# A mixture-of-experts block: the sixth expert's weights are loaded without waiting for the first gathers of tokens

## The chip, the cores and the metric

The kernel runs on one core of a Trainium2 chip. The metric is the device time of one execution in microseconds (us). Before the change three runs took 529.69, 526.3 and 536.53 us, median 529.69.

## The reference, cut to what matters

The kernel computes one decoder block on 512 tokens of width 1024: a mixer (conditioning vector, convolution branch, gated spatial branch, output projection), then a two-level mixture of 32 SwiGLU experts, then a final norm. The part that the change touches is the mixture. Every token picks one of 4 groups and in it 2 of 8 experts:

```python
for e in range(N_EXPERTS):                                   # 32
    hid = jax.nn.silu(t @ w_gate[e]) * (t @ w_up[e])         # 1024 -> 256
    y = y + gates[:, e:e + 1] * (hid @ w_down[e])            # 256 -> 1024
```

`w_gate[e]`, `w_up[e]` and `w_down[e]` are 1 MiB each in float32, so the experts' weights are 96 MiB in all.

## The kernel before

Each engine has its own written-out program (a block for SP, POOL, ACT, DVE and PE); they meet only at semaphores. **The mixer** ends with the output projection (L1362) of four tiles of 128 tokens. As each tile's residual is added (L1006), ACT squares and normalises it (L733, L745) and stores it into the DRAM tensor `xn_rows` (L747), whose landing counts up `xn2_stored`. Beside this PE turns the tiles (L1374), computes router logits (L1383) and counts the tokens of each expert (L1389, L1391).

**Routing and gathers.** The kernel does not run all tokens through all experts. For each expert, DVE marks which tokens chose it (`pick`, L1083), PE multiplies that with the token numbers (`find_rows`, L1453), DVE turns the result into row indices (L1089), and POOL issues an indirect DMA (`gather`, L558) that fetches 64 rows of 4 KB from `xn_rows` into one of XG = 3 buffers `xg`; its landing is `gathered[b]`. POOL gathers for experts 0 to 4 before the steps begin (L572, L573); 3 and 4 reuse buffers 0 and 1 and so wait until PE has turned these. While this chain runs PE fills its time with matmuls whose result nobody reads (`keep_busy`, L1403).

**One step per expert** (PE's `step`, L1487). In this order PE waits for and does: `find_rows` for expert e + 4; the gather of expert e + 1 (L1496) and the transposes of its tokens (`turn`, L1462); then the gate and up matmuls of expert e (L1470), the down matmuls of expert e - 1 (L1482), and the transpose of the hidden values (L1476). So the gate and up matmuls of the first expert stand behind the gather of the second one. Before step 0 PE waits for `gathered[0]` (L1542) and turns the first expert's tokens (L1546); ACT (L799) and DVE (L1149) scale half of them each. An expert with more than 64 tokens runs an extra block (`extra_blocks`) with a gather of its own (L581), on which the step waits; the trace has one. After its step the result rows are scattered by POOL (L566) to `y_rows`.

**The stream of weights** comes from SP alone. `load_gate_up` (L365, L366) and `load_down` (L371) issue one DMA of 1 MiB each. There are 6 ring slots, with a seventh buffer for gate and up weights in the tile `work`. Experts 0 to 4 are loaded during the mixer, then the gate and up weights of expert 6 (L435) once the projection is done. The weights of expert 5 go to ring slot 5, where `xn2` (the normalised tiles on their way to `xn_rows`) and `gt1b` lie, so they wait for the transposes, for all four stores and for all residuals. From then on each load waits until PE has left the slot it fills (L447 to L451). The scheduled order on SP is the order of the program; nothing is planned at run time.

The change is in SP's program:

Of the kernel before, what the change touches and what calls it, by code (L numbers as in the profile page):

```python
# [33 lines left out]
def build_block(nc, x, c, w_ada, b_ada, g_mix, w_in, conv_w, conv_b, conv_ln_g, conv_ln_b,  # L34
# [35 lines left out]
    XG = 3  # L70
# [8 lines left out]
    with ExitStack() as ctx:  # L79
# [3 lines left out]
        def sem(name):  # L83
            return ctx.enter_context(nc.semaphore(name))
# [33 lines left out]
        def ada_buf(b):  # L118
            return ring_at(b * ROUND, ROUND)
# [189 lines left out]
        gathered = [sem(f"gathered{b}") for b in range(XG)]  # L309
# [53 lines left out]
        def load_gate_up(eng, e):  # L363
            base, done = gate_up_at(e % GU_RING), gate_up_in[e % GU_RING]
            eng.dma_start(base[:, 0:GU_W // 2], gate_dram[e]).then_inc(done, 16)  # L365
            eng.dma_start(base[:, GU_W // 2:GU_W], up_dram[e]).then_inc(done, 16)  # L366

        def load_down(eng, e):
            slot, done = e % RING, down_in[e % RING]
            base = ring[:, slot * SLOT_W:(slot + 1) * SLOT_W]  # L370
            eng.dma_start(base[:, GU_W:SLOT_W], down_dram[e]).then_inc(done, 16)  # L371

        def load_expert(eng, e):

            load_gate_up(eng, e)
            load_down(eng, e)
# [14 lines left out]
        @block.sync  # L391
        def _(sp):
            for t in range(T):
                sp.dma_start(x_sb[:, t, :], x_rows[t]).then_inc(x_in[t], 16)

            def ada_unit(n):
                b = ADA_BUF[n]
                if b in ADA_BUF[:n]:
                    sp.wait_ge(ada_used, n - ADA_BUF[:n][::-1].index(b))
                r, k = n // KC, n % KC  # L400
                sp.dma_start(ada_buf(b), ada_v[:, k, r * ROUND:(r + 1) * ROUND]).then_inc(ada_in[b], 16)

            for n in range(KC):
                ada_unit(n)
            def win_block(q, dst, first):
                sp.dma_start(dst, win_dram[:, :, first:first + CW]).then_inc(win_in[q], 16)

            win_block(0, win_a, 0)
            win_block(1, win_g, CW)
            for n in range(KC, KC + 3):  # L410
                ada_unit(n)
            win_block(3, win_v, 3 * CW)
            for n in range(KC + 3, KC + 5):
                ada_unit(n)
            win_block(2, win_u, 2 * CW)
            for n in range(KC + 5, ROUNDS * KC):
                ada_unit(n)
            sp.wait_ge(glu_ready, CT)
            sp.wait_ge(sgu_w_ready, 2)
            sp.wait_ge(router_packed, 1)  # L420
            sp.dma_start(wout_sb, wout_dram).then_inc(wout_in, 16)


            sp.wait_ge(ada_used, ROUNDS * KC)
            sp.wait_ge(mod_rows_ready, ROUNDS)
            load_expert(sp, 0)
            load_expert(sp, 1)
            sp.wait_ge(z_done, 2 * CT + CT + T)
            load_expert(sp, 2)
            load_expert(sp, 3)  # L430
            sp.wait_ge(conv_out, CT)
            sp.wait_ge(sgu_out, CT)
            load_expert(sp, 4)
            sp.wait_ge(mix_done, 2 * T)
            load_gate_up(sp, RING)  # L435
            sp.wait_ge(xn2_turned, T)
            for b in range(2):
                sp.wait_ge(xn2_stored[b], 16 * T // 2)
            sp.wait_ge(x2_ready, 2 * T)
            for b in range(XG):  # L440
                sp.wait_ge(gathered[b], 16)
            load_expert(sp, 5)

            for e in range(RING, NE):
                old = e - RING
                if e + 1 < NE:
                    sp.wait_ge(gate_up_done, old + 1)  # L447
                    sp.wait_ge(step_passed, old + 1)
                    load_gate_up(sp, e + 1)
                sp.wait_ge(down_done, old + 1)  # L450
                load_down(sp, e)  # L451


            sp.wait_ge(step_passed, NE - GU_RING + 1)
            sp.dma_start(gfin, g_final.rearrange("(o d) -> o d", o=1).to_broadcast([P, D])
                         ).then_inc(gfin_in, 16)
            for b in range(YB):
                sp.wait_ge(scattered[b], 16 * len(range(b, NE, YB)))
            back = y_rows.rearrange("(h k t p) n -> t k p h n", h=2, k=2, p=P)
            for t in range(T):  # L460
                for k in range(2):
                    sp.dma_start(y_back[:, t, k], back[t, k]).then_inc(y_in[t][k], 16)
            for t in range(T):
                sp.wait_ge(out_ready, t + 1)
                sp.dma_start(out_rows[t], acc[:, t, :]).then_inc(out_stored, 16)
            sp.wait_ge(out_stored, 16 * T)
# [1131 lines left out]
```

## Time and profile before

| what | value |
|---|---|
| median of three runs | 529.69 us |
| the profiled execution's own time | 529.76 us |
| its span | 528.0 us |
| PE busy | 469.6 us (89%) |
| POOL busy | 145.3 us (28%) |
| mean DMA rate | 302 GB/s |
| moved | 159.70 MB |
| first gather issued at | 250.37 us |
| expert 5's first load issued at | 255.75 us |

Times inside the trace are from the start of its span. The sum of terms is made against the 529.76 us of the same execution. PE is busy nearly all the time after the mixer has begun, so a delay counts only where PE stands idle behind it, and the matmuls marked L1403 are busy time without use.

### The profile page before, as it was taken

The numbers are of one execution on the slowest core, as the hardware profiler recorded it, in microseconds if no ns is written. First come the engines' busy times: TensorE is split into PE (matmuls) and PEld (weight loads), VectorE is DVE, ScalarE is ACT, GpSimd is POOL, SyncE is SP. The second block draws the span as 40 slices with busy tenths as digits, with TensorE's granted clock in tenths as the row PEclk, the third lists the DMA queues.
The fourth block names the chain that finished last, engine by engine and source line by source line (L and its number), as shares of the span: only waits on it lengthen the run. The fifth ranks groups of instructions, "written<-read, shape, count | busy, mean of one in ns | idle before, by whom it ended". The sixth has DMA issues, their size and how long they took to land.

```text
span 528.0 us, 7396 instructions
## 1 busy us (share of the span) xinstructions
PE 469.6 (89%) x2541; PEld 234.7 (44%) x2541; DVE 235.1 (45%) x485; ACT 190.1 (36%) x418; POOL 145.3 (28%) x129
## 2 busy tenths in 40 slices
PE   0859999899999999999899999269999999999893
PEld 0314444444434344564455555035555555555441
DVE  2130799999998442456412222102222222211127
ACT  6120433746331322335433444024444443334213
POOL 8100576699400000001323323102222222221100
PEclk9988999999999999998989999779999999999998
DMA  8999954558408990015699999998999999999666
GB/s 323 422 392 388 385 209 144 163 202 306 172 0 337 421 423 15 40 79 200 220 367 379 367 379 394 399 413 321 379 369 389 376 381 393 385 391 418 265 218 274
DMA packets 35195, 159.70 MB, mean 302 GB/s; under 512 B 6836, under 2 KB 8372, under 8 KB 19774
## 3 DMA queue, kind: packets, MB, share of 16 engines
q1 hardware_dynamic: 25952, 147.33, 72.4%
q0 software_dynamic: 5408, 8.43, 4.8%
q10 hardware_dynamic: 3774, 3.14, 1.8%
q8 instruction: 35, 0.57, 0.4%
q14 instruction: 26, 0.21, 0.1%
HBM read 154.94 MB, written 12.85 MB: 318 GB/s over the span
## 4 chain that ended last, share of the span: by engine, by line
PE 74%; DMA 14%; DVE 6%; issue 2%; ACT 2%; SPq 1%; DVEq 0%; POOLq 0%
PE ps L1470 21%; PE ps L1270 16%; PE ps L1362 10%; PE ps L1482 9%; DMA ring<-in_w_up 6%; PE ps L1267 4%; PE ps L1462 3%; DMA ring<-in_w_in 3%; DMA ring<-in_w_ada 2%; PE ps L1403 2%; DVE ps L888 1%; PE ps L1383 1%; PE ps L1453 1%; PE ps L1476 1%; DMA ring<-y_rows 1%
## 5 line engine op out<-in xcount | busy, mean ns | idle before, releaser
L1470 PE MATMUL ps<-ring,work 128*64 128x256 f32 x928 | 116.1, 403 | 4.2 <-ACT work L777 2.6
L777 ACT ACTIVATE work<-ps,mod_col,a_col 128x64 f32<-128x64 f32 x256 | 79.4, 416 | 97.4 <-PE ps L1462 97.4
L1270 PE MATMUL ps<-ring 128*128 128x512 f32 x192 | 86.7, 612 | 2.8 <-DMA ring<-in_w_in 2.8
L1470 PEld LDWEIGHTS ps<-ring,work 128*64 128x64 f32 x928 | 66.2, 139 | 42.5 <-issue 5.5
L888 DVE SCALAR_TENSOR_TENSOR ps<-ring,conv_c,ps 128x512 f32<-128x512 f32 x116 | 80.7, 750 | 1.2
L529 POOL TENSOR_TENSOR ring<-ring 128x2048 f32<-128x2048 f32 x14 | 64.3, 4596 | 57.0 <-ACT ring L665 55.7
L566 POOL DMA_INDIRECT y_rows<-work x32 | 33.4, 1043 | 141.6 <-DVE work L1102 136.0
L1093 DVE TENSOR_TENSOR work<-work,ps 128x128 f32<-128x128 f32 x32 | 9.3, 289 | 124.0 <-ACT work L783 124.0
L1482 PE MATMUL ps<-ring,work 128*64 128x512 f32 x256 | 60.4, 592 | 0.8 <-DVE work L1097 0.8
L1270 PEld LDWEIGHTS ps<-ring 128*128 128x128 f32 x192 | 37.2, 196 | 51.3 <-issue 46.3
L1362 PE MATMUL ps<-work 128*128 128x512 f32 x128 | 57.3, 598 | 0.5 <-DVE work L982 0.5
L558 POOL DMA_INDIRECT work<-xn_rows,work x32 | 30.5, 953 | 36.0 <-DVE work L1089 19.6
L1102 DVE TENSOR_TENSOR work<-ps,work 128x512 f32<-128x512 f32 x33 | 22.9, 693 | 36.8 <-PE ps L1482 36.8
L1362 PEld LDWEIGHTS ps<-work 128*128 128x128 f32 x128 | 23.5, 190 | 30.4 <-issue 27.4
L665 ACT ACTIVATE ring<-ring,c_col 128x2048 f32<-128x2048 f32 x16 | 31.3, 1996 | 8.4 <-DMA ring<-in_w_ada 8.4
L1462 PE MATMUL ps<-ident,work 64*128 64x64 f32 x256 | 23.4, 234 | 8.0 <-DMA work<-xn_rows,work 7.6
L1482 PEld LDWEIGHTS ps<-ring,work 128*64 128x64 f32 x256 | 18.5, 135 | 24.3 <-issue 18.1
L1267 PE MATMUL ps<-ring 128*128 128x512 f32 x64 | 28.2, 595 | 0.0
L548 POOL CAST work<-tok_id 128x128 f16<-128x128 f32 x1 | 0.3, 326 | 100.2 <-PE ps L1362 100.2
L783 ACT ACTIVATE work<-ps 128x128 f32<-128x128 f32 x32 | 8.9, 279 | 48.5 <-PE ps L1470 48.5
L1210 PE MATMUL ps<-ring 128*32 128x512 f32 x64 | 9.9, 706 | 17.7 <-DMA ring<-in_w_ada 17.7
L1083 DVE TENSOR_TENSOR work<-slot_iota,work 128x512 f16<-128x512 f32 x32 | 22.0, 691 | 4.7 <-issue 2.3
(214 smaller groups left out, 400.6 us busy)
## 6 DMA issues: line engine op xcount, KB each, us to landing
ring<-in_w_down SPq DMA_DIRECT2D x32, 1024.0 KB, 19.7
ring<-in_w_gate SPq DMA_DIRECT2D x28, 1024.0 KB, 18.2
ring<-in_w_up SPq DMA_DIRECT2D x28, 1024.0 KB, 20.5
ring<-in_w_ada SPq DMA_DIRECT2D x24, 1024.0 KB, 9.6
ring<-in_w_in SPq DMA_DIRECT2D x4, 2048.0 KB, 20.1
work<-in_w_out SPq DMA_DIRECT2D x1, 4096.0 KB, 15.8
work<-in_w_gate SPq DMA_DIRECT2D x4, 1024.0 KB
work<-in_w_up SPq DMA_DIRECT2D x4, 1024.0 KB
```

The lines of the kernel that those rows point to most:

```text
L529: pool.tensor_tensor(total, total, ada_buf(ADA_BUF[n]), ALU.add).then_inc(ada_used, 1)
L558: pool.indirect_dma_start(tokens_at(b).rearrange("p k n -> p (k n)"), None, xn_rows, bass.IndirectOffsetOnAxis(row_idx[0:SLOTS, r, 0:1], 0 ...
L566: pool.indirect_dma_start(y_rows, bass.IndirectOffsetOnAxis(row_idx[:, r, 1:2], 0), y_exp[:, b], None, bounds_check=4 * S - 1, oob_is_err= ...
L665: act.activation(ada_buf(b), ada_buf(b), ACT.Copy, scale=c_col[:, k:k + 1]).then_inc(ada_scaled, 1)
L777: last = act.activation(dst[:, k, :], ps[:, bank, k * SLOTS:(k + 1) * SLOTS], ACT.Identity, bias=mod_col[:, 0, k:k + 1], scale=a2_col[:, k ...
L888: ins = dve.scalar_tensor_tensor(y_cat[:, i, :] if k == TAPS - 1 else ps[:, 4 + i % 2, :], y_pad[:, i, k:k + S], conv_c[:, i, k:k + 1], ps ...
L1267: last = pe.matmul(ps[:, bank, :], h_t[:, k, part], w[:, k, :], start=(k == 0), stop=(k == KC - 1))
L1270: last = pe.matmul(ps[:, bank, :], w[:, k, part], h_t[:, k, :], start=(k == 0), stop=(k == KC - 1))
L1362: last = pe.matmul(ps[:, bank, :], y_cat[:, m, t * P:(t + 1) * P], wout_sb[:, m, h * HALF:(h + 1) * HALF], start=(m == CT), stop=(m == CT ...
L1462: last = pe.transpose(ps[:, bank, k * SLOTS:(k + 1) * SLOTS], tokens_at(b)[:, k, :], ident[part, part])
L1470: last = pe.matmul(ps[SLOTS * j:SLOTS * (j + 1), bank, 0:2 * P].rearrange("p (g f) -> p g f", g=2), src[:, k, :], w[:, :, k, j, :], start= ...
L1482: last = pe.matmul(ps[SLOTS * j:SLOTS * (j + 1), bank, :], src[:, f * SLOTS:(f + 1) * SLOTS], w[:, f, j * HALF:(j + 1) * HALF], start=(f = ...
```

## The change

SP no longer waits for the landing of the gathers into the three buffers before it issues the three loads of expert 5. The other waits ahead of these loads stay. Nothing else is changed.

```diff
@@ -437,8 +437,6 @@
             for b in range(2):
                 sp.wait_ge(xn2_stored[b], 16 * T // 2)
             sp.wait_ge(x2_ready, 2 * T)
-            for b in range(XG):
-                sp.wait_ge(gathered[b], 16)
             load_expert(sp, 5)
 
             for e in range(RING, NE):
```

## Rows read from the trace of the kernel before

**Rows 1.** SP's waits, 200 to 264 us: waited for, us in total, times, longest.
```profile
SPq L441 <- DMA work<-xn_rows,work: 16.9, 3, 15.1
```

**Rows 2.** Timeline of SP's DMA issues, 236 to 285 us: start, duration, what.
```profile
237.83 0.33 SPq L365 DMA_DIRECT2D work<-in_w_gate  x1
...
255.75 0.33 SPq L365 DMA_DIRECT2D ring<-in_w_gate  x1
...
256.60 0.43 SPq L371 DMA_DIRECT2D ring<-in_w_down  x1
262.13 0.33 SPq L365 DMA_DIRECT2D ring<-in_w_gate  x1
```

**Rows 3.** The last store to xn_rows: its issue (timeline), its landing (line view, 243 to 245).
```profile
243.55 0.33 ACTq L747 DMA_DIRECT2D xn_rows<-ring  x1
...
DMA to landing us min/median/max: 4.1/4.1/4.1
```

**Rows 4.** Timeline of POOL, the gathers of experts 0, 1, 2 and 3.
```profile
250.37 1.10 POOL L558 DMA_INDIRECT work<-xn_rows,work  x1 [10.46 <-DVE work L1089]
251.78 0.94 POOL L558 DMA_INDIRECT work<-xn_rows,work  x1 [0.30 <-issue]
253.03 0.94 POOL L558 DMA_INDIRECT work<-xn_rows,work  x1 [0.30 <-issue]
255.60 0.93 POOL L558 DMA_INDIRECT work<-xn_rows,work  x1 [1.63 <-issue]
```

**Rows 5.** Landing of gathers 0, 1, 3, 4, then of the extra block's (336.53).
```profile
DMA to landing us min/median/max: 3.4/3.4/3.4
...
DMA to landing us min/median/max: 2.9/2.9/2.9
...
DMA to landing us min/median/max: 7.4/7.4/7.4
...
DMA to landing us min/median/max: 7.7/7.7/7.7
...
DMA to landing us min/median/max: 6.4/6.4/6.4
```

**Rows 6.** Landing of all 32 gathers of the steps.
```profile
DMA to landing us min/median/max: 2.6/8.0/9.0
```

**Rows 7.** Timeline of PE around the first two steps, idle time in brackets.
```profile
250.87 3.25 PE L1403 MATMUL ps<-x_sb,ident 128*128 128x256 f32 x8
254.05 0.71 PE L1546 MATMUL ps<-ident,work 64*128 64x64 f32 x8
...
254.88 0.71 PE L1462 MATMUL ps<-ident,work 64*128 64x64 f32 x8
256.14 3.85 PE L1470 MATMUL ps<-ring,work 128*64 128x256 f32 x32 [0.56 <-ACT work L799]
...
263.48 6.41 PE L1470 MATMUL ps<-ring,work 128*64 128x256 f32 x32
```

**Rows 8.** Windows: length, busy of PE, PEld, DVE, ACT, POOL, PEclk, DMA share, GB/s.
```profile
249.00:251.00 2.00, 2.00 (x21) 1.25 (x20) 2.00 (x7) 0.00 (x0) 0.63 (x1) 1.00 0.00 0
257.00:259.00 2.00, 2.00 (x22) 1.24 (x20) 0.59 (x2) 1.98 (x6) 0.54 (x1) 1.00 0.72 303
263.00:265.00 2.00, 2.00 (x14) 1.29 (x14) 0.00 (x0) 1.35 (x5) 0.59 (x1) 0.50 1.06 340
```

**Rows 9.** Timeline of PE at the extra block.
```profile
343.05 1.09 PE L1462 MATMUL ps<-ident,work 64*128 64x64 f32 x8 [7.64 <-DMA work<-xn_rows,work]
346.71 5.80 PE L1470 MATMUL ps<-ring,work 128*64 128x256 f32 x32 [2.57 <-ACT work L777]
```

**Rows 10.** Windows around the extra block, columns as above.
```profile
340.00:345.00 5.00, 1.09 (x8) 0.93 (x8) 0.00 (x0) 0.82 (x3) 0.00 (x0) 0.50 1.01 406
350.00:352.00 2.00, 2.00 (x16) 1.14 (x14) 0.00 (x0) 0.00 (x0) 0.00 (x0) 0.77 1.00 418
356.00:358.00 2.00, 0.71 (x12) 0.72 (x12) 1.35 (x3) 0.00 (x0) 0.53 (x1) 1.00 0.48 201
```

**Rows 11.** PE's waits, 230 to 528 us: waited for, us in total, times, longest.
```profile
PE ps L1470 <- DMA ring<-in_w_up: 1.1, 1, 1.1
```

**Rows 12.** Landing of all three loads of expert 5 (gate, up, down).
```profile
DMA to landing us min/median/max: 5.1/5.1/5.1
...
DMA to landing us min/median/max: 8.8/8.8/8.8
...
DMA to landing us min/median/max: 12.2/12.2/12.2
```

## The prediction

> **What bounds the kernel now.** The first view to read is PE's list of waits. After 230 us a single wait of PE is for weights: 1.1 us before the last expert's gate and up matmuls [rows 11]. So earlier weights have 1.1 us to give at the most, and whatever else the change does it does through PE's other waits. The second view is SP's: it stood 16.9 us in the removed wait, 15.1 of them for the first gather [rows 1], and issued expert 5's first load at 255.75 us [rows 2]. The third is the stretch where the gathers run. There the windows show an empty DMA system, share 0.00 from 249 to 251 us [rows 8], and the gathers issued into it landed 3.4 and 2.9 us after their issue [rows 5]. The fourth is PE in the same stretch: its filler matmuls run from 250.87 to 254.1 us and the first expert's tokens are turned at 254.05 [rows 7], while gather 0, issued at 250.37 [rows 4], had landed at 250.37 + 3.4 = 253.8. **The cover is 0.3 us**: PE's start into the experts hangs on the landing of the first two gathers.
>
> **What moves.** Two waits and nothing else are taken away, so SP comes to the loads when the last wait left is met. The residuals and transposes are done long before; the last store to xn_rows was issued at 243.55 and landed 4.1 us later, at 247.65 [rows 3]. SP then issues its three loads from about 247.7 instead of 255.75, **8.0 us earlier**, and 2.7 us ahead of gather 0. The issues themselves cost SP what they cost now; SP's queue holds nothing else until the first slot comes free at 262.13 [rows 2], so moving them delays no other load. POOL's queue gets no instruction more, nor do ACT, DVE and PE. The two DMAs loaded before, expert 6's gate and up weights, were issued at 237.83 [rows 2] and are out of the way.
>
> **Step 1, when the load is in flight.** In the trace the first expert-5 load was issued at 255.75 and DMA is at 0.72 of its share at 257 to 259 us [rows 8], so data flow some 2 us after the issue. Moved, they flow from about 249.7. 3 MiB are 3.15 MB; at the 418 GB/s of a full stretch [rows 10] these take 7.5 us, with the three gathers of 64 rows of 4 KB (0.79 MB) among them 9.4 us, so until about 259. The three first gathers, issued at 250.37, 251.78 and 253.03 [rows 4], all fall into this.
>
> **Step 2, the gathers in a loaded system.** No row shows these three gathers beside a load. The bounds are gathers elsewhere. Below: unloaded, as now, 3.4 and 2.9. Above: the whole expert-5 load, whose third DMA landed 12.2 us after its issue [rows 12]. Between them, and nearest, is gather 3: issued at 255.60, the moment at which expert 5's load was issued, and landed after 7.4 us; gather 4 took 7.7 and the extra block's 6.4 [rows 5]. I take 7.4 for both. Gather 0 then lands at 257.8 and gather 1 at 251.78 + 7.4 = 259.2.
>
> **Step 3, what PE does with that.** Gather 0 at 257.8 gives the turn (0.71 [rows 7]) until 258.5 and the scaling on ACT, after which the gate and up matmuls could start; in the trace they start 256.14 - 254.05 = 2.1 us after the turn began [rows 7], so at 259.9. Gather 1 at 259.2 gives its turn until 259.9. Both chains end together: the first gate and up matmuls start at about 259.9 instead of 256.14, **+3.8 us**. With gathers of 6.4 us it is +2.8, with the median of all 32, 8.0 [rows 6], it is +4.4. Gather 2 (at about 260.4) is wanted one step later; that step's turn came at some 6 us after 256.14 in the trace, and it moves along. No cover.
>
> **Step 4, the clock.** A PE that stands idle is run at a lower clock afterwards. The trace shows it in two places: the extra block's gather left PE idle for 7.64 us, and the gate and up matmuls behind it took 5.80 us [rows 9] instead of 3.85 [rows 7], at a granted clock of 0.50 [rows 10]; and already in step 1 they took 6.41 at 0.50 [rows 7, 8]. (Full is 2.4 GHz, 0.50 is 1.2 GHz.) With the change PE is idle from 254.1 to 257.8 and, but for 0.7 us, to 259.2: 4.4 us. The price is bounded by 0, when the slow stretch that now covers step 1 merely moves up, and by 6.41 - 3.85 = 2.6 plus 0.4 for a turn at half clock (1.09 against 0.71 [rows 7, 9]), 3.0 in all, when it is added. I take the extra block's, the nearest in kind (idle behind a gather): 5.80 - 3.85 = **+1.95 us**.
>
> **Step 5, what the lead is worth later.** An 8 us lead of the stream would matter at the end, where PE waits 1.1 us. But between 356 and 358 us the DMA share is 0.48 [rows 10]: the extra block holds PE so long that the stream runs out of work, since every further load waits for a slot that PE must leave. Before this no wait of PE is for weights [rows 11]. So the lead is used up in a place where it buys nothing: 0, bounded by -1.1. The extra block's gather is no quicker either: share is 1.01 from 340 to 345 and still 1.00 at 350 to 352 [rows 10], and 8 us less of queue leaves it loaded at 336.53.
>
> **The sum.** 3.8 + 1.95 + 0 = +5.75; 529.76 + 5.75 = 535.5 us. The profiled execution is within 0.1 us of the median of the runs shown, so it stands for it.
>
> **Rivals.**
> *The load blocks the gathers altogether* (slower by more than 2%): the gathers get through only behind the load. Expert 5's down weights landed 12.2 us after issue [rows 12], so moved, with its issue 0.85 us behind the first [rows 2], at 247.7 + 0.85 + 12.2 = 260.8; gather 1 lands then or 1 to 3 us after, matmuls start at about 263.5, +7.4, and with a full clock price of 3.0 it is +10.4, 540.2 us. It decides once gather 1 needs over 11 us. Against it: none of the 32 gathers took over 9.0 us, their median is 8.0 [rows 6]. Chance 0.12.
>
> *Fair sharing* (no change to speak of): the gather takes turns with the weights and loses only as much as it moves. 262 kB at half of 418 GB/s take 1.25 us instead of 0.63, so each gather costs 0.6 more: gather 0 at 254.4, gather 1 behind it at 255.9, matmuls at 256.7, +0.5, 530.3 us. Against it is the 7.4 of gather 3, which met a load just begun [rows 5]; for it, that the load's data have flowed for less than 1 us when gather 0 is issued. Chance 0.17. The Trainium skill, DMA: Bandwidth & Descriptors, under "Queues, rings and completion order", has the engines take turns between queues packet by packet, which is this rival where a gather's packets are few; by that rule the time would be near 530, and the trace's 7.4 us does not bear it out.
>
> *The lead pays* (not slower): the stream is 8 us ahead, the 1.1 us before the last expert go [rows 11], and the extra block's gather finds the queue empty and lands in 3.4 instead of 6.4 [rows 5]: -3.0 - 1.1 = -4.1, 525.7 us, if the front costs nothing. It decides if the backlog at 336.5 is under 8 us; it is about 20, since shares stay at 1.00 until past 352 and fall only from 356 [rows 10]. The softer form, in which the front costs nothing and step 1's slow stretch (2.6 us) is missed by luck, gives 527. Chance 0.10 together.
>
> *Nothing is moved*: if the stores land later than the gathers, the wait that is left replaces the removed one. 247.65 against 253.8 [rows 3, 5] speaks against it; 529.8, chance 0.03.
>
> **Numbers.** The forecast has the remaining 0.58, with its own range from +2.8 + 0 (532.6) to +4.4 + 3.0 (537.2). The runs shown scatter from 526.3 to 536.53, so a median can be a few us off by itself. Range: down over fair sharing to 528.5, up short of the blocked case to 540.0. About what a measurement can tell from no change is 2%, here 10.6 us: slower than that (over 540.3) takes half of the blocked case and a tail of scatter, 0.1; faster than 519.1 has no mechanism, 0.02; within 2%, 0.88.
>
> **What would show it.** In the changed kernel SP's first load of expert 5 at about 247.7 (step 1); gathers 0 and 1 landing after 6.4 to 8 us (step 2); idle time of PE before the turns at L1546 and L1462, and L1470 of the first expert starting at 259 to 260.5 (step 3); that group at 5.8 to 6.4 us instead of 3.85, with step 1's as slow as before (step 4); a dip of the DMA share around the extra block that is deeper and begins earlier, and the wait of about 1 us before the last expert as before (step 5). I am wrong if gather 1 lands within 4 us, or if step 1's slow stretch disappears when the first one appears, which leaves 533.6.

## The result, and the profile after

Four runs of the changed kernel took 535.01, 533.3, 537.89 and 537.77 us, median 536.39, against 529.27 for the kernel before beside them. The measured ratio, which is not the quotient of the two medians, is 1.0112 with a 95% interval of 1.0069 to 1.0154: the change costs about 6 us (3.7 to 8.2; the medians alone lie 7.1 apart). That is inside the 2% called "no change", but the interval stays clear of 1. Its profiled execution took 535.01 us with a span of 533.3, so the two spans differ by 5.3 us. The changed kernel's lines stand two lower than those of the kernel before (L1470 is L1468).

SP's waits and issues in the changed kernel first. The wait that is left is the one for the last store to `xn_rows`; expert 5's loads follow it at 246.74 us (255.75 before [rows 2]), and the next load, expert 7's gate weights, goes out at 268.06 (262.13 before [rows 2]).

```profile
SPq L438 <- DMA xn_rows<-ring: 9.0, 1, 9.0
```

```profile
246.74 0.33 SPq L365 DMA_DIRECT2D ring<-in_w_gate  x1
...
247.58 0.43 SPq L371 DMA_DIRECT2D ring<-in_w_down  x1
268.06 0.33 SPq L365 DMA_DIRECT2D ring<-in_w_gate  x1
```

POOL's issues of gathers 0 and 1 in the changed kernel, and under them how long each took to land, from the view of their line:

```profile
249.88 1.11 POOL L556 DMA_INDIRECT work<-xn_rows,work  x1 [11.05 <-DVE work L1087]
251.29 0.94 POOL L556 DMA_INDIRECT work<-xn_rows,work  x1 [0.30 <-issue]
```

```profile
DMA to landing us min/median/max: 8.4/8.4/8.4
...
DMA to landing us min/median/max: 8.3/8.3/8.3
```

They took 8.4 and 8.3 us where they had taken 3.4 and 2.9 [rows 4, 5]. Gather 0 lands at 258.3, gather 1 at 259.6. The landing of expert 5's gate, up and down weights in the same kernel:

```profile
DMA to landing us min/median/max: 4.8/4.8/4.8
...
DMA to landing us min/median/max: 7.9/7.9/7.9
...
DMA to landing us min/median/max: 11.8/11.8/11.8
```

The last of them lands at 247.58 + 11.8 = 259.4: the gathers come in about when the load ahead of them is through, gather 0 1.1 us before its end. The windows show it from the side of the DMA system and of PE (columns as in [rows 8]):

```profile
252.00:254.00 2.00, 1.63 (x4) 0.38 (x2) 0.00 (x0) 0.00 (x0) 1.17 (x2) 1.00 1.01 426
254.00:256.00 2.00, 0.00 (x0) 0.00 (x0) 0.00 (x0) 0.00 (x0) 0.00 (x0) 1.00 1.01 330
256.00:258.00 2.00, 0.00 (x0) 0.00 (x0) 0.00 (x0) 0.00 (x0) 0.00 (x0) 0.66 0.92 232
258.00:260.00 2.00, 1.55 (x15) 1.42 (x16) 0.43 (x2) 0.43 (x2) 0.00 (x0) 0.50 0.07 23
...
264.00:268.00 4.00, 2.28 (x19) 1.10 (x15) 0.58 (x2) 0.96 (x2) 0.17 (x1) 1.00 0.11 33
```

From 254 to 258 us no compute engine does anything while the DMA system is full or nearly so; from 264 to 268 the DMA share is 0.11, because expert 7's load waits for PE. PE's granted clock falls to 0.50 (1.2 GHz) after its idle time. PE's timeline:

```profile
250.38 3.25 PE L1401 MATMUL ps<-x_sb,ident 128*128 128x256 f32 x8
258.45 1.08 PE L1544 MATMUL ps<-ident,work 64*128 64x64 f32 x8 [4.82 <-DMA work<-xn_rows,work]
...
259.72 1.08 PE L1460 MATMUL ps<-ident,work 64*128 64x64 f32 x8
260.92 5.03 PE L1468 MATMUL ps<-ring,work 128*64 128x256 f32 x32
...
269.00 3.85 PE L1468 MATMUL ps<-ring,work 128*64 128x256 f32 x32
...
349.58 6.68 PE L1468 MATMUL ps<-ring,work 128*64 128x256 f32 x32 [2.57 <-ACT work L775]
...
361.88 5.44 PE L1468 MATMUL ps<-ring,work 128*64 128x256 f32 x32
```

In the kernel before, the group behind the extra block was:

```profile
358.10 3.85 PE L1470 MATMUL ps<-ring,work 128*64 128x256 f32 x32
```

PE's waits in the changed kernel:

```profile
PE ps L1544 <- DMA work<-xn_rows,work: 4.8, 1, 4.8
...
PE ps L1468 <- DMA ring<-in_w_up: 1.1, 1, 1.1
```

The wait of 4.8 us is new; the 1.1 before the last expert is as it was [rows 11]. Four groups of matmuls carry the clock: the first expert's took 5.03 us (3.85 before), the second's 3.85 (6.41 before [rows 7]), the extra block's 6.68 (5.80 before [rows 9]), and the group behind that one 5.44 (3.85 before).

Read from both timelines, the difference of 5.3 us is made up so (hidden transposes are L1476 before, L1474 after; the second to last column is the difference of the two times, the last what its stretch adds):

| moment | before | after | difference | added |
|---|---|---|---|---|
| gather 0 issued | 250.37 | 249.88 | -0.49 | -0.49 |
| first expert's gate and up matmuls start | 256.14 | 260.92 | +4.78 | +5.27 |
| hidden transpose of the second step | 271.53 | 274.49 | +2.96 | -1.82 |
| hidden transpose ahead of the extra block | 332.33 | 335.17 | +2.84 | -0.12 |
| next step's hidden transpose behind it | 363.60 | 368.97 | +5.37 | +2.53 |
| last hidden transpose | 499.00 | 504.48 | +5.48 | +0.11 |
| end of the span | 528.0 | 533.3 | +5.3 | -0.18 |

So of the 5.3 us lost at the front 1.8 are back by the second step. The changed kernel is 2.8 us behind when it comes to the extra block, and nearly half of its final difference is added there.

### The profile page after: what moved, and what is told of

The parts are those of the page before. It is cut to its first block, busy times and chain, and to the rows that moved or that the text cites. A ratio compares the mean times of both kernels' runs of the same rounds, so it can differ in the third digit from the quotient of the medians.

```text
span 533.3 us, 7395 instructions
## 1 busy us (share of the span) xinstructions
PE 471.2 (88%) x2541; PEld 235.8 (44%) x2541; DVE 235.2 (44%) x485; ACT 190.2 (36%) x418; POOL 145.3 (27%) x129
## 4 chain that ended last, share of the span: by engine, by line
PE 73%; DMA 14%; DVE 7%; issue 2%; ACT 2%; SPq 1%; DVEq 0%; POOLq 0%
PE ps L1468 21%; PE ps L1268 16%; PE ps L1360 10%; PE ps L1480 9%; DMA ring<-in_w_up 6%; DMA ring<-in_w_ada 4%; PE ps L1265 4%; PE ps L1460 3%; DMA work<-xn_rows,work 3%; DVE ps L886 1%; PE ps L1381 1%; PE ps L1474 1%; PE ps L1451 1%; DMA ring<-y_rows 1%; PE ps L1208 1%
## 5 line engine op out<-in xcount | busy, mean ns | idle before, releaser
L1468 PE MATMUL ps<-ring,work 128*64 128x256 f32 x928 | 117.2, 405 | 3.8 <-ACT work L775 2.6
L1468 PEld LDWEIGHTS ps<-ring,work 128*64 128x64 f32 x928 | 66.8, 140 | 42.7 <-issue 6.6
```

The source lines that it names most:

```text
L1468: last = pe.matmul(ps[SLOTS * j:SLOTS * (j + 1), bank, 0:2 * P].rearrange("p (g f) -> p g f", g=2), src[:, k, :], w[:, :, k, j, :], start= ...
```

## The experiments

Theory A: a gather issued beside a full load does not land until that load is nearly through; PE waits for it, and that wait is the loss. Theory B: much of the loss is the clock, that is, which matmuls fall into a slow stretch. Theory C: the lead of the weights is lost at once. Ratios are to the kernel before, run beside each.

**e1_again**, the changed kernel with no edit.

> The changed kernel once more. Theory A (the loaded DMA system delays the first two gathers, PE stands idle until they land): again 5 to 7 us over the kernel before, gather 0 landing 8 us or more after its issue, the first gate and up matmuls 5 us later after gather 0's issue than before. The clock's part (Theory B: a large share of the loss is which matmuls fall into a stretch of low clock) would show as slow matmul groups at other places than in the first trace of this kernel: in that trace the group of the first expert took 5.03 us and that of the second 3.85, and behind the extra block 6.68 and 5.44. If A alone sets the loss the ratio stays near 1.011 whatever these do; if B does, the ratio moves by 0.4% or more.

Measured: 537.36 us, ratio 1.0161 (1.0129 to 1.0192). By the ratio that is 8.5 us, above the 5 to 7 expected. Gathers 0 and 1 took 8.2 and 8.0 us, the first expert's matmuls began 10.8 us after gather 0's issue (11.0 in the first trace, 5.8 before), and the slow groups are the same four to 0.3 us: 5.10, 3.85, 6.38, 5.44. The intervals of the two measurements of this one kernel overlap only from 1.013 to 1.015; its loss lies between 4 and 10 us. The ratio moved by 0.5%, as was expected of B, but the slow groups stayed where they were, so this is no evidence for B.

**e2_down_early**

```diff
+            load_down(sp, 5)
             for b in range(XG):
                 sp.wait_ge(gathered[b], 16)
-            load_expert(sp, 5)
+            load_gate_up(sp, 5)
```

> Only the down weights of expert 5 (1 MiB) are issued ahead of the removed wait, gate and up behind it. 1 MiB flows for some 2.5 us from 248.6 to 251 in the trace's time, so it is gone when gather 1 begins and nearly gone when gather 0 does. Theory A with a delay that grows with the load still queued: gather 0 lands after 4 to 5 us, PE starts 0.5 to 1.5 us later than before, total +0.5 to +1.5 us. Rival (any load in flight costs a gather its 7 to 8 us): gather 0 and 1 land after 7 us or more, total +4 to +6.

Measured: 528.45 us, ratio 0.9998 (0.9971 to 1.0026), no loss at all. The two gathers took:

```profile
DMA to landing us min/median/max: 3.4/3.4/3.4
...
DMA to landing us min/median/max: 3.1/3.1/3.1
```

That is as with nothing in flight [rows 5], although the 1 MiB, issued at 247.24, landed only 5.7 us later, at 252.9. PE's first matmuls began 5.8 us after gather 0's issue, as before. So 1 MiB issued 2.9 us ahead costs a gather nothing. Theory A came out even milder than expected. (The second expert's group took 5.44 us and the extra block's 5.35, together 1.4 us less than before, so the clock helped this total a little.)

**e6_two_early** has gate and up (2 MiB) ahead of the wait and down behind it.

```diff
+            load_gate_up(sp, 5)
             for b in range(XG):
                 sp.wait_ge(gathered[b], 16)
-            load_expert(sp, 5)
+            load_down(sp, 5)
```

> Gate and up weights of expert 5 (2 MiB) are issued ahead of the removed wait, down behind it. 2 MiB flow from about 248 to 253.5. Theory A in the form that a gather lands when the queued load is through: gathers 0 and 1 land about 253.5 to 255, that is 4 to 5 us and 3 to 4 us after their issue, PE starts 0.5 to 1.5 us late, total +0.5 to +2 us. Form in which any load in flight costs a fixed 7 to 8 us: landings of 7 to 8, total +5.

Measured: 534.87 us, ratio 1.0105 (1.0048 to 1.0161). Landing of gathers 0 and 1, windows, and PE's first two experts:

```profile
DMA to landing us min/median/max: 6.5/6.5/6.5
...
DMA to landing us min/median/max: 5.5/5.5/5.5
```

```profile
254.00:256.00 2.00, 0.26 (x1) 0.00 (x0) 0.00 (x0) 0.00 (x0) 0.10 (x1) 1.00 0.82 166
256.00:258.00 2.00, 0.90 (x12) 0.81 (x12) 0.08 (x1) 0.08 (x1) 0.00 (x0) 0.88 0.04 12
```

```profile
259.26 6.21 PE L1471 MATMUL ps<-ring,work 128*64 128x256 f32 x32
...
268.93 6.49 PE L1471 MATMUL ps<-ring,work 128*64 128x256 f32 x32
```

The gathers landed at 257.0 and 257.4, the up weights at 256.5. With e2 and the change this is a series: 1, 2 and 3 MiB ahead of them give gather 0 3.4, 6.5 and 8.4 us (the 1 MiB are down weights, the 2 MiB gate and up). The first is its time in an empty system; the other two bring it in within 1.1 us of the last load ahead (256.5 and 259.4 against 257.0 and 258.3). Between the forms of the expectation, the growing one holds; its sizes (4 to 5 us, +0.5 to +2) were too small.

But the growth has an end, and a gather does not wait for all that is queued ahead of it. In the kernel before, SP issued down weights at 325.79 and POOL a gather at 329.00. Their landings, the weights' first:

```profile
DMA to landing us min/median/max: 25.6/25.6/25.6
...
DMA to landing us min/median/max: 8.0/8.0/8.0
```

The gather landed at 337.0, the weights issued before it at 351.4. Through the whole stream a gather takes about 8 us [rows 6], also when that long a queue stands ahead of it. So the 8.4 us behind 3 MiB may be this price as well as the end of the load; no run with more than 3 MiB ahead of the first gathers tells the two apart.

The total is as high as the change's for another reason: PE's first matmuls were only 3.0 us late, but here both of the first two experts ran slow, so the slow stretch was added and did not move.

**e5_gather_delay** gives the gathers their delay without the load.

```diff
                 pool.wait_ge(rows_ready, e + 1)
                 ...
+                if e == 0:
+                    for _ in range(3):
+                        link(pool.memset(xg, 0.0))
                 pool.sem_inc(passed_on, 1)
                 pool.indirect_dma_start(
```

> The order of loads of the kernel before, but POOL clears the gather buffers three more times (3 x 1.8 us) between the first row indices and the first gather, so the first two gathers land about 5.4 us later with nothing in flight beside them. This takes the changed kernel's delay without its load. Theory A (the loss is PE's wait for the gathers and what the clock makes of it): the same loss as the change, 534 to 538 us, low clock at the first expert's matmuls. Rival (the early load costs something more than the late gathers, or its lead gives something back): a total that differs from the changed kernel's by over 2 us.

Measured: 539.03 us, ratio 1.0174 (1.0118 to 1.0231). Gather 0 was issued at 256.01, took 3.4 us, and PE waited:

```profile
259.55 1.09 PE L1549 MATMUL ps<-ident,work 64*128 64x64 f32 x8 [5.37 <-DMA work<-xn_rows,work]
...
262.02 5.77 PE L1473 MATMUL ps<-ring,work 128*64 128x256 f32 x32
```

The delay came out 1.1 us longer than the change's (262.02 against 260.92), and the total is 1.7 us over e1's. The extra block's groups are slow here too (6.53, 5.44). Expert 5's loads were late too (261.31, 5.6 us after the kernel before), but PE started 5.9 us late, so the stream kept its place before PE. So a late gather alone makes the whole loss; the early load adds nothing to it and gives nothing back that these intervals can tell.

**e11_wait_two** waits for gathers 0 and 1 only.

```diff
-            for b in range(XG):
+            for b in range(2):
                 sp.wait_ge(gathered[b], 16)
```

> Only the wait for the third gather is taken away, so expert 5 is loaded from about 254.7 us, when gathers 0 and 1 have landed and gather 2 has been in flight for 1.7 us. Theory A: gathers 0 and 1 land as before, gather 2 is wanted only in the second step, total unchanged within 0.3%. A rival in which any load ahead of any gather costs time gives +1 us or more.

Measured: 529.89 us, ratio 1.0006 (0.998 to 1.0031): no change, with expert 5's first load issued at 254.72. Of the three waits the first two matter. Its trace also has a slow stretch nobody delayed into place. The second expert took 3.85 us, but at the extra block PE shows:

```profile
345.01 6.51 PE L1470 MATMUL ps<-ring,work 128*64 128x256 f32 x32 [2.57 <-ACT work L777]
...
357.13 5.44 PE L1470 MATMUL ps<-ring,work 128*64 128x256 f32 x32
```

**e3_after_warm**, the changed kernel with fillers where PE stood idle.

```diff
-            keep_busy(3, HALF)
+            keep_busy(8, HALF)
             pe.wait_ge(gathered[0], 16)
```

> The changed kernel with eight instead of three filler matmul groups (L1403 of the kernel before) ahead of the first turn, about 4.3 us more work inside the time in which PE stood idle. Theory A: the wait for the gather stays, about 0.5 us of idle time instead of 4.8; the low clock before the first expert goes (turns 0.71 instead of 1.08, its matmuls 3.85 instead of 5.03, -1.9 us) but the stretch behind it returns at the second expert (6.41 instead of 3.85, +2.6), so the total is within 1.5 us of the changed kernel. Theory B (the clock is a large part): 2 to 4 us faster than the changed kernel.

Measured: 534.08 us, ratio 1.0117 (1.006 to 1.0174), 3.3 us under e1. PE's timeline:

```profile
259.05 0.68 PE L1544 MATMUL ps<-ident,work 64*128 64x64 f32 x8 [0.91 <-DMA work<-xn_rows,work]
...
261.12 3.85 PE L1468 MATMUL ps<-ring,work 128*64 128x256 f32 x32 [0.56 <-ACT work L797]
...
268.03 3.85 PE L1468 MATMUL ps<-ring,work 128*64 128x256 f32 x32
```

The first expert ran at full clock and the slow stretch did not come back at the second, nor behind the extra block (5.57 and 3.85). The first matmuls began 11.0 us after gather 0's issue, as late as in the changed kernel. The traced execution is the fastest of four that reach from 530.93 to 538.26 us, so it shows the fillers' gain at its best. So the traces show B as a part of what the changed kernel takes; by the two ratios it is 2.3 us, with intervals that allow anything from -1 to 6. The rest, the later start, no filler takes away.

**e4_before_warm** puts fillers into the kernel before.

```diff
                 gate_up(xt[:, b2], 2 + b2, gu_slot, gate_up_done)
+                if first:
+                    keep_busy(4, HALF, 5)
                 ...
                     find_rows(e, picks_x, ov_found)
+                    keep_busy(8, HALF, 5 + b2)
```

> The kernel before with filler matmuls at the two places where PE stood idle and its clock fell: four 512-column groups behind the first expert's gate and up matmuls, eight in the extra block ahead of the wait for its gather. If the low clock is a cost by itself, L1470 of the second expert takes 3.85 instead of 6.41 us and the extra block's 3.85 instead of 5.80, together 2.6 + 1.9 + 0.4 = 4.9 us less, less up to 1 us for fillers that outlast their wait: 524 to 526 us. If the clock falls for another reason than idle time, no change or +1 us.

Measured: 551.95 us, ratio 1.0429 (1.039 to 1.0468), far from any theory. The clock did as expected (second expert 3.85, extra block 3.84 us). But the eight fillers lasted 8.81 us, past the gather's landing, and PE's waits after 230 us begin with a row that has no like of this size in another trace:

```profile
PE ps L1470 <- issue: 14.3, 7, 3.3
```

PE stood still in the middle of matmul groups, with nothing to wait for that the profile shows. The stalls lie in the steps up to the extra block, long before the fillers in it run: the hidden transpose ahead of it came at 353.62, 21.3 us later than before.

**e9_fill2** has only the first of the two edits, with two groups.

```diff
                 gate_up(xt[:, b2], 2 + b2, gu_slot, gate_up_done)
+                if first:
+                    keep_busy(2, HALF, 5)
```

> The kernel before with two 512-column filler groups behind the first expert's gate and up matmuls and none in the extra block. In the run with four of them there the second expert's matmuls took 3.85 us; here they should take 3.85 to 5 instead of 6.41, with nothing held up by the fillers (they end at about 261.4, PE's next work came at 260.7 at the earliest). If that run's stalls of PE came from the fillers in the extra block, this kernel has none: -1.5 to -2.5 us, 527 to 528. If they came with any added matmul, it is 5 us or more slower.

Measured: 528.75 us, ratio 0.9983 (0.9958 to 1.0007). The second expert took 3.85 us and the hidden transpose behind it came at 268.64, 18.15 us after gather 0's issue instead of 21.16: 3 us gained by then. At the end 1.0 us of span is left of it. Of the stalls of e4 there is one of 1.0 us left, and e1, e5 and e11, which add no matmul, have one of 0.8 to 1.3 us too. So e4's hang on the fillers in the extra block or on the amount added, not on any added matmul.

**e12_fill2_down** joins e9's and e2's edits.

```diff
+            load_down(sp, 5)
             for b in range(XG):
                 sp.wait_ge(gathered[b], 16)
-            load_expert(sp, 5)
+            load_gate_up(sp, 5)
             ...
                 gate_up(xt[:, b2], 2 + b2, gu_slot, gate_up_done)
+                if first:
+                    keep_busy(2, HALF, 5)
```

> Both edits that cost nothing by themselves: the two filler groups behind the first expert's gate and up matmuls, and expert 5's down weights ahead of the removed wait. The fillers take the slow second expert away (-1.6 to -2.6 us up to there), and the stream is 2.5 us further on than with the fillers alone, which had a wait of 1.5 us before the last expert; if these gains are kept to the end it takes 526 to 528 us, 0.4% to 0.6% less than the kernel before. If the low clock comes back at the extra block (6.5 and 5.44 us in place of 5.8 and 3.85, as in the run with two of the three waits), it is equal to the kernel before.

Measured: 529.31 us, ratio 0.9996 (0.9967 to 1.0024). The second form of the expectation: second expert 3.85 us, extra block 6.35 and 5.44. No version tried that does all of the kernel's work beats the kernel before by more than its measurement can tell.

**e10_late** moves expert 5's loads the other way.

```diff
-            for b in range(XG):
-                sp.wait_ge(gathered[b], 16)
+            for b in range(2):
+                sp.wait_ge(gathered[b], 32)
+            sp.wait_ge(gathered[2], 16)
```

> Expert 5's loads wait for two gathers more (3 and 4, the second ones of buffers 0 and 1), so they are issued about 5 us later than in the kernel before, at about 261.5. Gathers 3 and 4 then land in about 3 us instead of 7.4 and 7.7. If the lead of the stream is worth nothing while the extra block lets it run dry: no change, 529 to 530. If the stream's position matters, 1 to 5 us slower.

Measured: 533.04 us, ratio 1.0073 (1.005 to 1.0096): slower, though the front lost nothing and both first experts ran at 3.85 us. The loads went out at 261.80, 6.05 us later. PE's waits say where it went:

```profile
PE ps L1471 <- DMA ring<-in_w_up: 4.6, 3, 2.5
```

Three waits for weights in the last steps (1.1 us in one before [rows 11]), and one group there at 5.45 us after such a wait. And at the extra block, where the kernel before has a DMA share of 0.48 for 2 us [rows 10], this one has no dip (0.98 from 354 to 356 us): by these windows the block leaves the stream one or two us to spare, an estimate, and not six. So the stream's position is not free: the kernel before stands where issuing the loads 6 us later costs about 4 us and, by the change, issuing them 9 us earlier gains nothing.

**e7_short_before and e8_short_after** shorten the extra block in both kernels, so that it no longer lets the stream run dry. They leave out the block's gather, its token transposes, its gate and up matmuls and its activation, so they compute something else and serve only for this comparison.

```diff
-                    pe.wait_ge(ov_gathered, 16 * n + 16)
-                    turn(XG, b2, ov_turned)
                     ...
-                    down(hid_t_x, 5 + b2, slot, ov_down)
+                    down(hid_t[:, b2], 5 + b2, slot, ov_down)
```

> The kernel before with the extra block cut short: it leaves out the extra block's gather, token transposes, gate and up matmuls and activation, and scatters the down matmuls of the step's own hidden values. PE stands about 9 instead of 21 us there, so the stream of weights does not run dry. Lead at 336 us is about 20 us, and each step takes 6.8 us of PE but some 7.9 us of the stream (3.15 MB at 400 GB/s), so PE should wait for weights for about 8 to 12 us in the last steps, in place of 1.1. Span about 520 us.

> The same shortened extra block in the changed kernel. Theory C (the lead is lost at once, because the next load waits for the first expert's matmuls, which are 5 us late, and the DMA system stands empty until then): with the stream as the bound it is later too, 3 to 5 us slower than the shortened kernel before. Rival (the lead is lost only because the extra block lets the stream run dry): here it pays, PE waits 3 to 8 us less for weights at the end, and the shortened changed kernel is equal to the shortened kernel before or up to 3 us faster.

Measured: 526.58 and 530.66 us, each over 10 runs: with the stream as the bound the changed kernel is 4.1 us slower (intervals to the common kernel before: 0.9905 to 0.9962 and 1.0005 to 1.0069). e7 was expected to have a span of about 520 us; it was 527.4. PE's waits for weights, first without, then with the change:

```profile
PE ps L1461 <- DMA ring<-in_w_up: 12.7, 8, 2.3
```

```profile
PE ps L1459 <- DMA ring<-in_w_up: 9.8, 7, 1.9
```

The changed one waits 2.9 us less there, or 2.5 with the waits for the buffer in `work` (0.6 and 1.0 us): at the second step's hidden transpose the changed one is 5.4 us late (269.93 and 275.33), at the last 2.7 (498.02 and 500.76). (e7's trace is the slowest of its ten runs, so the spans differ by less than the medians.) So half of the delay is taken back. The total is in the range that was expected of Theory C, but the lead is not worthless when the stream is the bound, so Theory C holds in a weaker form.

## Why the prediction was right, and where it was not

The total (535.5 forecast against 536.39, +5.75 against +5.3 in the traces) and its sign were right, and so was the main mechanism: the early load delays the first two gathers, and PE waits for them. That the total fits so well is luck in part. The front was sized 1.5 us too low, the stretch behind it, by the clock, 3.8 us lower than forecast (-1.8 for +1.95), and 2.5 us came at the extra block, which stood in no term.

**Step 1**, when the load goes out: right. 246.74 us, 3.1 ahead of gather 0 where 2.7 was forecast. The remaining wait is the store's, as said. (The prediction speaks of two waits taken away; they are three, one for each buffer [rows 1].)

**Step 2**, gathers in a loaded system: undersized. 7.4 us was taken from gather 3; it was 8.4 and 8.3. Gather 3 had been issued 0.15 us ahead of its load, gather 0 came 3.1 us behind one. The median of all 32 gathers, 8.0 [rows 6], which the prediction used only for its upper bound of +4.4, was nearer. The series e2, e6, change shows that the delay grows with what is ahead, up to about this size. The blocked-gather rival had the time nearly right: it put the load's end at 260.8 and gather 1 after it, and they were 259.4 and 259.6. As a rule it fails: the gather at 329.00 passed weights that landed 14 us after it.

**Step 3**, PE: undersized by the same, +5.27 for +3.8. Of the 1.5 us between them, 1.0 is gather 0's landing (8.4 for 7.4) and 0.4 the turn of its tokens at half clock (1.08 for 0.71), which step 4 had only in its upper bound. No cover but the 0.3 us was found, and e11 and e5 confirm that the first two gathers are what counts.

**Step 4**, the clock: this step failed. It took +1.95 at the first expert, with the second as slow as before. Measured: +1.18 at the first and -2.56 at the second, -1.4 together, the slow stretch having moved up; the prediction named this form as its lower bound and as what would prove it wrong. Then +0.88 and +1.59 came at the extra block, which stood in no term. All in all the four groups cost 1.1 us more than before. The same pair of slow groups (6.35 to 6.7, then 5.44) came in both traces of the changed kernel, in e5, e11 and e12, and stayed away in e2, e3, e6, e9 and e10. In e11 and e12 no gather was late, so it is not the change's delay as such that brings them, but where the stretches happen to fall. Nor does idle time right ahead of a group decide it: PE stood idle for 0.7 and 1.2 us ahead of the second expert's group both in the kernel before and in e11, and it took 6.41 us in one and 3.85 in the other. What decides it is left open.

**Step 5**, the lead: the number was right (0; the wait before the last expert is 1.1 us as before), the reason was not. The lead was gone long before the extra block. The early loads were through at 259.4, but the next load, expert 7's, waits for the first expert's matmuls, which the early load itself made late, and went out at 268.06. Its up weights took, before and after the change:

```profile
DMA to landing us min/median/max: 12.7/12.7/12.7
...
DMA to landing us min/median/max: 9.1/9.1/9.1
```

Issued at 262.50 and 268.43, they landed at 275.2 and 277.5: the stream was already 2.3 us later than before, and PE 3.0. The dip of the DMA share, forecast as deeper and earlier, was as deep and came 4 us later (0.47 from 360 to 362 us, 0.48 from 356 to 358 before). And "earlier buys nothing" does not mean "later costs nothing", as e10 shows.

**The rivals.** Fair sharing would have landed gather 0 after 4 us; it took 8.4 behind 3 MiB. For one gather alone, the Trainium skill's DMA: Bandwidth & Descriptors, under "Anatomy of one DMA — SWDGE (gpsimd) path", gives 2.0 us and the bytes over 436 GB/s; for 262 kB that makes an estimate of 2.6 us. The unloaded gathers here took 2.6 to 3.4, so the trace agrees at the lower end. In the steady stream they take 8.0 at the median [rows 6]. The Trainium skill's turns between queues packet by packet (the same page, "Queues, rings and completion order") agree with the gather at 329.00, which passed weights queued ahead of it; they did not keep gathers 0 and 1 near their unloaded time, which is what the rival had made of them.

## What to carry to other kernels

Before a large load is moved ahead of a small transfer, look for who waits for the small one: here 0.8 MB of gathers had PE waiting with 0.3 us of cover, and 3 MiB of weights that PE does not use before 293 us (its timeline before the change) went in front of them. Count what is in flight at the moment of issue: here 1 MiB ahead cost a gather nothing, 2 MiB 3 us and 3 MiB 5 us, and a stream that was never empty no more than that at the median. A lead in a stream whose next load waits for the consumer is worth no more than the consumer's own progress.

## What the runs showed of the hardware

- A gather of 64 rows of 4 KB took 3.4, 6.5 and 8.4 us behind 1, 2 and 3 MiB issued 2.9 to 3.3 us ahead of it, on another queue. In the steady stream it took 8.0 us at the median and 9.0 at most in the kernel before, while weights issued 3.2 us ahead of one that took 8.0 took 25.6.
- Low-clock stretches came at other groups from version to version, and their sum was not the same either: the four groups that they touched cost over their 3.85 us 4.5 us in the kernel before, 5.6 in the changed one, 7.0 in e6, 1.7 in e3 and 1.9 in e9. Ratios as different as 1.0112 and 1.0161 for one kernel warn that a few us of this are not told apart by a handful of runs.
- Sixteen more filler matmuls in the extra block and eight in the first step (e4) came with 14.3 us of stalls of PE inside matmul groups that the profile gives no releaser for; with four in the first step (e9) there was 1.0 us, as in kernels without them. Whether these are instructions that arrive late beside a full DMA system was not tested.
